# Expert inputs gathered in pairs, gate-weighted selection turned once, last down product by banks

## The diff under test

- Inputs of two experts are gathered at once, with a selection matrix of 256 columns, in four quarters of two 128-row blocks; this happens at the end of items 1, 3 and 5 and before item 0. Items 0, 2, 4 and 6 end without a gather; the last item and possible extra ones gather singly as before.
- Quarters 2 and 3 reuse banks 2 and 3, so they wait for the cuts of quarters 0 and 1.
- `sel_w` (selection times gate) is transposed in place of `sel`; VectorE makes the 0/1 scatter matrix and the gate of each slot from it (a compare and a maximum), in place of six one-column matmuls on TensorE and two copies on ScalarE.
- The parts of `a` have two buffers, and the last group's transposes move to between the halves of the down product before it.
- The last down product finishes bank 4, then bank 5; the first of its two weight chunks is released in the middle of the second bank.

```diff
-        sel_w, at = part(work, at, TT, W)
+        sel_w, _ = part(bs[:, :, :, :].rearrange("p l b t -> p (l b t)"), 0, TT, W)
...
-        sel = over_work("sel", [P, TT, W])
+        sel = over_work("sel", [P, TT, 2 * W])
...
+        xs_hi, xs_lo = slots_of(x_hi), slots_of(x_lo)
+        y_hi = nc.alloc_sbuf_tensor_at("y_hi", [P, KB, W], F32R, offset=ext_at)
+        y_lo = nc.alloc_sbuf_tensor_at("y_lo", [P, KB, W], F32R, offset=ext_at + 4 * KB * W)
+        odd_hi = nc.alloc_sbuf_tensor_at("odd_hi", [P, GB * W], F32R, offset=ws_at)
+        odd_lo = nc.alloc_sbuf_tensor_at("odd_lo", [P, GB * W], F32R, offset=ws_at + 4 * GB * W)
+        a_hi = [v[:, 0:GB * W].rearrange("p (f n) -> p f n", f=GB) for v in (ad_hi, odd_hi)]
+        a_lo = [v[:, 0:GB * W].rearrange("p (f n) -> p f n", f=GB) for v in (ad_lo, odd_lo)]
...
-            def gather(n, half):
-
-                pe.wait_ge(sel_ready, n + 1)
+            def gather_pair(p, q):
+
+                pe.wait_ge(sel_ready, p + 1)
+                for k in range(2 * q, 2 * q + 2):
+                    for t in range(TT):
+                        for rows in (h_tok_hi, h_tok_lo):
+                            last = mm(bank[2 + q % 2][:, k % 2 * 2 * W:(k % 2 + 1) * 2 * W],
+                                      rows[:, t, k * P:(k + 1) * P], sel[:, t, :],
+                                      start=(t == 0 and rows is h_tok_hi), stop=(t == TT - 1 and rows is h_tok_lo))
+                last.then_inc(gathered, 1)
...
+            def gather_one(n, half):
+
+                pe.wait_ge(sel_ready, PAIRS + n - N_EXPERTS + 1)
...
-                                      rows[:, t, k * P:(k + 1) * P], sel[:, t, :],
+                                      rows[:, t, k * P:(k + 1) * P], sel[:, t, 0:W],
...
-            gather(0, 0)
-            gather(0, 1)
+            for q in range(4):
+                if q >= 2:
+                    pe.wait_ge(x_lo_done, q - 1)
+                gather_pair(0, q)
...
                         if kind == "gate" and g == 0:
-                            pe.wait_ge(x_lo_done, i * 2 + half + 1)
+                            pe.wait_ge(x_lo_done, x_from + (half + 1 if after == "one" else 2 * half + 2))
...
-                def down(g):
-
+                def down(g, half):
+
+                    p = item_place["down", g, half]
                     pe.wait_ge(a_lo_done, i * E_GROUPS + g + 1)
-                    for half in range(2):
-                        p = item_place["down", g, half]
-                        pe.wait_ge(lo_done, i * CPI + START + p + 1)
-                        for f in range(GB // 2):
-                            ff = half * (GB // 2) + f
-                            for d in range(2):
+                    pe.wait_ge(lo_done, i * CPI + START + p + 1)
+                    for f in range(GB // 2):
+                        ff = half * (GB // 2) + f
+                        for d in range(2):
+                            at = f * D_MODEL + d * 512
+                            last = parts(bank[4 + d][:, :], a_hi[g % 2][:, ff, :], a_lo[g % 2][:, ff, :], START + p,
+                                         slice(at, at + 512), g == 0 and ff == 0, False)
+                    last.then_inc(chunk_done, 1)
+
+                def last_down():
+
+                    g = E_GROUPS - 1
+                    pe.wait_ge(a_lo_done, i * E_GROUPS + g + 1)
+                    for d in range(2):
+                        for half in range(2):
+                            p = item_place["down", g, half]
+                            pe.wait_ge(lo_done, i * CPI + START + p + 1)
+                            for f in range(GB // 2):
+                                ff = half * (GB // 2) + f
                                 at = f * D_MODEL + d * 512
-                                last = parts(bank[4 + d][:, :], a_hi[:, ff, :], a_lo[:, ff, :], START + p,
-                                             slice(at, at + 512), g == 0 and ff == 0,
-                                             g == E_GROUPS - 1 and ff == GB - 1)
-                        last.then_inc(chunk_done, 1)
+                                last = parts(bank[4 + d][:, :], a_hi[g % 2][:, ff, :], a_lo[g % 2][:, ff, :], START + p,
+                                             slice(at, at + 512), False, ff == GB - 1)
+                            if d == 1:
+                                last.then_inc(chunk_done, 1)
+                        if d == 0:
+                            last.then_inc(y_half, 1)
...
                 pe.wait_ge(added, i * KB + KB)
                 for t in range(TT):
                     rows = TILE_ROWS[t]
-                    nc.tensor.transpose(bank[7][:, t * P:t * P + rows], sel[0:rows, t, :].bitcast(F32),
-                                        ident[0:rows, 0:rows])
-                for t in range(TT):
-                    rows = TILE_ROWS[t]
-                    last = mm(bank[7][:, TOKENS:TOKENS + 1], sel_w[0:rows, t, :], ones[0:rows, 0:1],
-                              start=(t == 0), stop=(t == TT - 1))
+                    last = nc.tensor.transpose(bank[7][:, t * P:t * P + rows], sel_w[0:rows, t, :], ident[0:rows, 0:rows])
                 last.then_inc(sel_turned, 1)
                 hidden("up", 0)
                 for g in range(1, E_GROUPS):
@@ -716,31 +749,49 @@
                     hidden("gate", g)
                     turn(g - 1)
                     hidden("up", g)
-                    down(g - 1)
-                turn(E_GROUPS - 1)
-                gather(i + 1, 0)
-                down(E_GROUPS - 1)
-                gather(i + 1, 1)
+                    down(g - 1, 0)
+                    if g == E_GROUPS - 1:
+                        turn(g)
+                    down(g - 1, 1)
+                if after == "pair":
+                    gather_pair(x_next, 0)
+                    gather_pair(x_next, 1)
+                if after == "one":
+                    gather_one(i + 1, 0)
+                last_down()
+                if after == "pair":
+                    for q in (2, 3):
+                        pe.wait_ge(x_lo_done, 4 * x_next + q - 1)
+                        gather_pair(x_next, q)
+                if after == "one":
+                    gather_one(i + 1, 1)
...
+                if after == "pair":
+                    pe.wait_ge(x_lo_done, 4 * x_next + 3)
+                if after == "one":
+                    pe.wait_ge(x_lo_done, 4 * PAIRS + 2 * (i + 1 - N_EXPERTS) + 1)
                 for d in range(KB):
                     if d % 4 == 0:
                         pe.wait_ge(y_lo_done, i * 2 + d // 4 + 1)
-                    if d == 6:
-                        pe.wait_ge(x_lo_done, i * 2 + 4)
+                    if d == 6 and after == "pair":
+                        pe.wait_ge(x_lo_done, 4 * x_next + 4)
+                    if d == 6 and after == "one":
+                        pe.wait_ge(x_lo_done, 4 * PAIRS + 2 * (i + 1 - N_EXPERTS) + 2)
...
-            with pe.Fori(0, N_EXPERTS - 1) as i:
-                item(i)
+            with pe.Fori(0, PAIRS - 1) as j:
+                item(2 * j, 0, 4 * j)
+                item(2 * j + 1, 1, 4 * j, "pair", j + 1)
+            item(N_EXPERTS - 2, 0, 4 * (PAIRS - 1))
             pe.wait_ge(table_ready, 1)
             n_items = pe.value_load(table[0:1, 0:1], min_val=N_EXPERTS, max_val=N_EXPERTS + MAX_EXTRA)
             with pe.Fori(N_EXPERTS - 1, n_items) as i:
-                item(i)
+                item(i, 1, 2 * i, "one")
...
+            def pair_hi(p, q):
+                act.wait_ge(gathered, 4 * p + q + 1)
+                A(xs_hi[:, :, 2 * q:2 * q + 2, :], bank[2 + q % 2][:, :].rearrange("p (k e n) -> p e k n", k=2, e=2),
+                  ACT.Copy).then_inc(x_hi_done, 1)
...
-                        if kind == "act" and g == 0:
-                            act.wait_ge(sel_turned, i + 1)
-                            A(scat[:, :], bank[7][:, 0:TOKENS], ACT.Copy)
-                            A(slot_gate[:, :], bank[7][:, TOKENS:TOKENS + 1], ACT.Copy).then_inc(scat_ready, 1)
...
-                tokens_hi(i + 1, 0)
+                if after == "pair":
+                    pair_hi(x_next, 0)
+                    pair_hi(x_next, 1)
+                if after == "one":
+                    tokens_hi(i + 1, 0)
...
-                act.wait_ge(chunk_done, i * CPI + SPLIT + CPI)
                 act.wait_ge(scat_ready, i + 1)
                 for half in range(2):
+                    if half:
+                        act.wait_ge(chunk_done, i * CPI + SPLIT + CPI)
+                    else:
+                        act.wait_ge(y_half, i + 1)
                     A(y_hi[:, 4 * half:4 * half + 4, :], bank[4 + half][:, :].rearrange("p (k n) -> p k n", k=4),
                       ACT.Copy, scale=slot_gate[:, 0:1]).then_inc(y_hi_done, 1)
-                tokens_hi(i + 1, 1)
-
-            with act.Fori(0, N_EXPERTS - 1) as i:
-                item(i)
+                if after == "pair":
```

(155 more changed lines are left out.)

## The computation

```python
def moe_swiglu(h, w_router, w_gate, w_up, w_down):
    logits = (h @ w_router).astype(jnp.float32)
    top_logit, top_e = lax.top_k(logits, TOP_K)
    gates = jax.nn.softmax(top_logit, axis=-1).astype(h.dtype)
    ...
    def expert_block(args):
        tok, e = args
        xb = h_pad[tok]
        return (jax.nn.silu(xb @ w_gate[e]) * (xb @ w_up[e])) @ w_down[e]
    ...
    return jnp.zeros((T, D), h.dtype).at[sorted_tok].add(y_assign * w_assign[:, None])
```

## Where the time went without the edit

| what | value |
|---|---|
| median of 3 runs | 1666.08 us (1663.39 to 1668.79) |
| the profiled execution: its time, its span | 1666.74 us, 1665.0 us |
| mean granted clock of TensorE | 0.967 |
| PE busy | 1563.0 us, 94% |
| DVE busy | 1246.0 us, 75% |
| ACT busy | 964.7 us, 58% |
| expert products (L650) | 896 groups for each of x_hi (two) and x_lo, 448 for each of ad_hi (two) and ad_lo |

### Profiler output for the unedited kernel

The page is one execution under the profiler, slowest core; times in us unless marked ns, Lnnn a source line. Parts: engine busy times, 40 slices in busy tenths (PEclk is TensorE's granted clock), DMA queues, the critical chain, the costliest instruction groups (busy, mean ns, idle before and its releaser), DMA issues.

```text
span 1665.0 us, 22278 instructions
## 1 busy us (share of the span) xinstructions
PE 1563.0 (94%) x8431; PEld 1362.1 (82%) x8431; DVE 1246.0 (75%) x1180; ACT 964.7 (58%) x817; POOL 141.8 (9%) x131
## 2 busy tenths in 40 slices
PE   4868999989986879999999999999999999999997
PEld 3857999989986758888888888888888888888886
DVE  3894444435569548988988888888888888988985
ACT  4323433334443227767767777777777776776774
POOL 3545000000045300000000000000000000000000
PEclk8989899999998789999999999999999999999999
DMA  9338445444423527998998998998998998998990
GB/s 289 127 102 100 127 152 168 164 139 163 153 97 106 41 75 258 369 368 305 368 379 291 371 369 295 365 383 295 373 370 294 374 376 298 365 375 291 368 367 29
DMA packets 214025, 428.73 MB, mean 257 GB/s; under 512 B 9168, under 2 KB 66448, under 8 KB 213968
## 3 DMA queue, kind: packets, MB, share of 16 engines
q1 hardware_dynamic: 209056, 424.67, 72.1%
q0 software_dynamic: 1984, 2.10, 2.2%
q10 hardware_dynamic: 2928, 1.18, 0.4%
HBM read 425.55 MB, written 2.37 MB: 257 GB/s over the span
## 4 chain that ended last, share of the span: by engine, by line
issue 65%; PE 23%; DVE 7%; DMA 3%; POOL 1%; ACT 1%; SPq 0%; ACTq 0%; POOLq 0%; DVEq 0%
PE bank L460 21%; DVE work L1071 4%; DVE w_lo L974 2%; DMA out_conv_c_s<-ext_c 1%; DMA ring<-in_w_in 1%; PE bank L432 1%; DVE r L1001 1%; PE bank L438 0%; PE bank L447 0%; PE bank L526 0%; POOL rstd_tok L1378 0%; ACT w_hi L784 0%; ACT h L846 0%; DVE r L966 0%; POOL ext_a L1396 0%
## 5 line engine op out<-in xcount | busy, mean ns | idle before, releaser
L1325 DVE TENSOR_TENSOR w_lo<-ring,w_hi 128x2048 fp32r<-128x2048 f32 x320 | 731.9, 2290 | 101.7 <-ACT w_hi L925 100.7
L925 ACT ACTIVATE w_hi<-ring 128x2048 fp32r<-128x2048 f32 x320 | 613.8, 1918 | 175.2 <-PE bank L650 174.6
L650 PE MATMUL bank<-w_hi,x_hi 128*128 128x512 f32 x896 | 356.1, 397 | 1.4 <-issue 0.9
L650 PE MATMUL bank<-w_hi,x_lo 128*128 128x512 f32 x896 | 349.9, 390 | 0.0
L650 PE MATMUL bank<-w_lo,x_hi 128*128 128x512 f32 x896 | 349.2, 390 | 0.0
L460 PE MATMUL bank<-x_hi,w_hi 128*128 128x288 f32 x832 | 255.0, 306 | 13.1 <-DVE x_lo L980 10.7
L460 PE MATMUL bank<-x_lo,w_hi 128*128 128x288 f32 x832 | 250.7, 301 | 0.0
L460 PE MATMUL bank<-x_hi,w_lo 128*128 128x288 f32 x832 | 249.8, 300 | 0.0
L650 PEld LDWEIGHTS bank<-w_hi,x_hi 128*128 128x128 f32 x896 | 168.7, 188 | 36.9 <-issue 2.7
L650 PEld LDWEIGHTS bank<-w_hi,x_lo 128*128 128x128 f32 x896 | 168.5, 188 | 36.1
L650 PEld LDWEIGHTS bank<-w_lo,x_hi 128*128 128x128 f32 x896 | 168.9, 188 | 33.0
(11 more groups left out here) (202 smaller groups left out, 1721.9 us busy)
## 6 DMA issues: line engine op xcount, KB each, us to landing
ring<-in_w_e_gate SPq DMA_DIRECT2D x112, 1024.0 KB, 6.5
ring<-in_w_e_up SPq DMA_DIRECT2D x112, 1024.0 KB, 6.7
ring<-in_w_e_down SPq DMA_DIRECT2D x112, 1024.0 KB, 6.5
ring<-in_w_in SPq DMA_DIRECT2D x16, 1024.0 KB, 9.1
ring<-in_w_ff_gate SPq DMA_DIRECT2D x14, 1024.0 KB, 4.9
ring<-in_w_ff_up SPq DMA_DIRECT2D x14, 1024.0 KB, 5.1
ring<-in_w_ff_down SPq DMA_DIRECT2D x14, 1024.0 KB, 4.9
ring<-in_w_out SPq DMA_DIRECT2D x8, 1024.0 KB, 5.4
```

Of the source, the lines that this page charges most:

```text
L650: ins = mm(out, x, w[slot][:, columns], start=(first and n == 0), stop=(last and n == 2), skip_group_check=True)
L925: A(w_hi[(START + p) % SPLIT][:, :], ring[(START + p) % SLOTS][:, :], ACT.Copy).then_inc(hi_done, 1)
L1325: V.tensor_tensor(w_lo[(START + p) % SPLIT][:, :], ring[(START + p) % SLOTS][:, :], w_hi[(START + p) % SPLIT][:, :].bitcast(F32), ALU.subt ...
```

## A guess before measuring

TensorE, 94% busy, was taken to bound the expert stage; removed work alone would give 1640 us, but waits made the terms sum to +9.4 us, taken as +6: 1672 us, between 1656 and 1681, slower by over 0.3% with chance 0.55.

## Timing with the edit

The edit cost 1.3% of the run time.

The changed kernel takes 1687.82 us (median of 4 runs, 1685.37 to 1688.88) against 1666.91 us of the kernel before (1663.39 to 1668.79) measured beside it: a ratio of 1.0126, 95% interval 1.0105 to 1.0147. It is 21 us slower.

What follows compares the result with a forecast made beforehand.

Steps and rivals of the forecast that it cites:

- Saved gathers turn into waits: Ends without a gather: waits for the last `a` and `y_lo` replace the gather saved; such a boundary gains only 0.2 us.
- the third gathered quarter: Pair's end: its cut stands behind both `y_lo` before the scatter; boundary about 2.9 us later, 2.1 net, three times.
- By banks: Last down product: its first weight chunk is released at three quarters instead of the middle, 1.4 us later against its start.
- The sum of +9.4 us: Whole kernel: -0.8 + 6.3 - 0.8 + 2.7 + 2.0, taken as +6 because some waits should be absorbed.
- The longer selection on VectorE: Selecting for two experts takes six VectorE operations; 0.9 us of stall on each of three.
- The four dependent quarters before item 0: Gathering ahead of item 0, in four dependent quarters, costs 2 us.

Runs made afterwards that it cites:

- run 48: Not a run label: in "Both run 48 products" the words are a verb and a count, the products both kernels execute ahead of item 0.
- filler gathers: The changed kernel with the single-width gather products put back at the ends of items 0, 2, 4 and 6, results unused: 1685.63 us, ratio 1.0126 to before.

## Review

### Why the prediction was right in direction and wrong in size

The forecast was 1672 us, 5 to 6 us slower; the kernel became 21 us slower, 1687.8 against 1666.9.

**The main cause, shown.** Item ends without a gather, and the cuts that the new order delays, leave TensorE waiting: 23.1 us of waits for VectorE's cuts between the first and the last item's scatter, where there were none. These waits alone use up the 20.6 us of products saved. What makes the kernel slower by 21 us comes with them: 14.9 us of slower steps, most of them at half clock behind stops, and 4.4 us more of stops at TensorE's loop. With the changed kernel's second weight cut moved behind the output cuts, and nothing else, the time fell from 1.0126 to 1.0053 of the time before. With the removed gathers put back as unused work, 21 us of it, it stayed at 1.0126.

**Saved gathers turn into waits: right, and well sized.** The forecast said that the last low part of `a` would come 2 us late at an end without a gather; it was 1.8 us. It had `y_lo` hold the scatter to 0.6 us after the time at which it had started before; that wait was 3.63 us, and the two waits together, 5.4 us, were as long as the gather taken out, 5.3 us. It said that the third gathered quarter would hold the scatter at a pair's end; that wait was 2.1 us. These are the terms that came from following each queue in order, with durations from the rows.

**By banks: right.** With the last down product done bank by bank, the forecast counted a release of the weight chunk 1.4 us later; with the old order of that product alone put back, each wait for `y_lo` and for the gathered quarter was 1.4 us shorter and the ratio fell to 1.0066.

**A stop costs more than its length: the step that failed.** The sum of +9.4 us took each wait at its own length and the products after it at their old pace. The trace shows the granted clock at 1.00 (2.4 GHz) before a stop of 3.63 us and at 0.50 (1.2 GHz) for the 3 us behind it, scatter products 0.24 us apart in place of 0.13. Steps slower than at full clock grew by 14.9 us. About 10.6 us of them lie in the 23.6 us at half clock, where the kernel before has none; 3.6 us are products that read the second buffer of `a`, 0.235 us apart at full clock against 0.228 for the first buffer, a price of that buffer which the forecast did not have either; the rest is mostly the first step behind each wait. The Trainium skill, "TensorE: Matmul & The Clock Gate", in its section on HAM oscillation, tells of a kernel whose repeated waits send TensorE back to half rate each time; this case's trace agrees, with 0.50 behind each of the four waits of 3.6 to 3.8 us. A stop's own length does not settle it, though: stops of 2.1 us left the clock at 1.00 three times in the changed kernel and once with its loop written out, where two others of 2.1 us were followed by 0.50.

**The loop body: not seen at all.** The diff doubles the body of TensorE's loop, and the forecast had no term for it. The kernel before, with that alone, took 1674.3 us against 1662.9 (ratio 1.0067) and stopped 4.4 and 4.1 us at its two jumps back; with the changed kernel's loop written out the stops of 2.5 and 2.7 us went, and 5.5 us with them. The records show what is waited for, a fetch of instructions: a 16 KB packet of the instruction queue lands within each stop, and in the kernel before that queue moves nothing from 752 to 1537 us, over all six jumps back. The trace counts 605 products and as many weight loads in an item of the kernel before, 1,210 instructions a body, and such a body jumps back with no stop; 2,420 (the doubled body of before) and about 2,300 (the changed kernel) stop it. The Trainium skill, "Runtime: NRT & Kernel Launch", section "Instruction fetch mechanics", gives TensorE's instruction memory as 2,048 instructions; the bodies here lie on both sides of that number and agree with it. The Trainium skill says in the same section that a taken branch to a target outside the current window of two pages, of 256 instructions each, has to fetch it first; by that the body of 1,210 would have to fetch as well, and the trace, which shows no packet and no stop there, does not agree. That the threshold is there and not elsewhere between 1,210 and 2,300 no run here shows.

**Two small terms had the wrong size.** The longer selection on VectorE was put at 0.9 us of stall for each pair; it measured 0.16 us of wait for a weight cut. The four dependent quarters before item 0 were put at 2 us of loss; from the first gather product to the first expert product the time fell from 10.3 to 8.5 us. Both run 48 products there and wait for none of the cuts; in the changed kernel the clock rose from 0.50 to full after 29 of them (steps of 0.21 us, then 0.12 us), in the kernel before it rose only behind the gather. That is not luck of one execution: the variants of the changed kernel need 8.2 to 8.5 us, those of the kernel before 10.3 us. And the sum, 9.4 us, was shaded to 6 us in the hope that some waits are absorbed; the ends did come out a little cheaper than forecast, far less than the slower steps cost.

Put together: 9.4 us, plus 14.9 for the slower steps, plus 4.4 for the stops, less 3.8 and 2.2 for the two small terms, is 22.7 us, where 21 were measured. By the waits and gathers measured, each end without a gather came about 0.6 us and each pair's end 0.4 us cheaper than forecast, 3.4 us in all, and waits for weight cuts ahead of the first scatter took 1.1 us more.

**What stays open.** How the 14.9 us of slower steps divide between the clock and the second buffer is read from the records, not isolated by a run, and why products that read the second buffer start further apart is not known. What besides a stop's own length makes the clock fall is not known either. The stop at the jump back is 2.5 to 3.2 us in the changed kernel and its reordered variants and 4.1 to 4.4 us in the doubled kernel before; the records show that the packet of instructions starts within 0.5 us of the stop's beginning in the former and 1.4 to 1.6 us behind it in the latter, and not why. A kernel with the old order of the last product, the weight cut moved and the loop written out, all together, was not run, so whether pairs can win at all is not known.

### What to carry to other kernels

Work of the bounding engine that stands where the other engines' queues catch up is not idle fat: before taking it out, follow every in-order queue to the next thing the engine waits for, and ask what stands ahead of it there. Price a stop of TensorE at its length plus the half-clock steps that can follow it (here 1.4 us behind 3.6 us of scatter wait), and do not count on a shorter stop to be spared. When a diff lengthens a hardware loop's body on TensorE, price the jump back as well: two jumps cost 11 to 13 us in the kernel before with its loops or TensorE's alone doubled, and 5.5 us in the changed kernel. When a second buffer is added for an operand of TensorE, compare the steps of the products that read it.

### What the runs showed of the hardware

- Gather products with 256 moving columns start 0.120 us apart, those with 128 columns 0.111 us apart: twice the columns for 8% more time, at full clock; at half clock, ahead of item 0, both start 0.213 us apart. The saving that the change aimed at is real.
- In the changed kernel stops of 2.1 us left the granted clock at 1.00, and stops of 3.6 us and more were followed by 0.50 for 3 to 5 us; a stop of 2.7 us did so as well, beginning 2.4 us after one of 2.1 us had ended. In its variants 0.50 also followed two of three stops of 2.1 us (loop written out), three of four of 1.8 us (weight cut moved) and two of four of 1.0 to 1.2 us (filler gathers), while one of 3.2 us left 1.00 (weight cut moved): a stop's length alone does not tell.
- A jump back over about 2,300 to 2,420 TensorE instructions stops it 2.5 to 4.5 us, and a 16 KB packet of instructions lands within each of these stops; over 1,210 it shows neither packet nor stop, and the same 2,300 written out straight bring packets and no stop.
- Expert products that read the second buffer of `a` start on average 0.231 to 0.237 us apart at full clock, by kind of product, those that read the first 0.227 to 0.230, in the changed kernel and in its four variants; the cause is not known.
- The name on a wait can mislead: the stop at the jump was put down to a VectorE cut in one kernel, where the cut that was needed had ended 8 us before the stop began.
